# A hybrid layer step: two moved steps in the attention pipelines, and the last residual additions and stores put on other engines

## What was changed

- In the prompt's attention, ScalarE's `o_evac(t - 2)` moves from ahead of the exponentials and of `copy_pt(u)` to behind them.
- In the cross-attention, TensorE's `y_trans(i)` moves ahead of `x_values(i)`, and `y_values(i)` ahead of `x_trans(i + 1)`.
- At the end, VectorE does all residual additions, each behind its product, and GpSimd none. The reciprocal root lies in one buffer, `rstdp`, for all three chunks, so `pre_std` of the second and third chunk waits until VectorE has multiplied with the one before (`n_t`). The first chunk's products stand behind other additions of the down projection. The output goes in six stores of four slices each, issued by ScalarE, two of them within the third chunk's work, in place of seven issued by SyncE.

```diff
@@ -218,7 +218,7 @@
         def rstd_of(p, w):
             if p < P_MEM:
                 return g("rs")[:, cs(p)]
-            return g("frst")[:, 0:w] if p == P_MEM else g("sqa")[:, p - P_END, 0:w]
+            return g("frst" if p == P_MEM else "rstdp")[:, 0:w]
 
         def pre_sq(act, p, i, src, w):
 
@@ -233,6 +233,8 @@
             act.wait_ge(n_pc, 4 * p + 4)
             if p < P_MEM:
                 act.wait_ge(n_lo, 4 * p + 4)
+            if p > P_END:
+                act.wait_ge(n_t, 1 + p - P_END)
             r = rstd_of(p, w)
             alink(act, act_f(r, B[7][:, 0:w], ACT.Ln, bias=eps6[:, :] if p < P_END else 0.0, scale=1.0 / D))
             act_f(r, r, ACT.Exp, scale=-0.5).then_inc(n_std, 1)
@@ -584,12 +586,6 @@
                 sp.dma_start(g(f"cV{b % 2}")[:], cmv[b].rearrange("(t p) c -> p t c", p=P)).then_inc(ld_cv[b % 2], 16)
             weights(I_WX + 2, N_ITEMS)
 
-            for i, n in ((0, 2), (2, 2), (4, 2), (6, 2), (8, 2), (10, 1), (11, 1)):
-                c, k = i // 4, slice(i % 4 * 2, i % 4 * 2 + 2 * n)
-                sp.wait_ge(n_res, 4 * CH + i + n)
-                sp.dma_start(y_o[:, k, cs(c)], g("Hback")[:, k, cs(c)]).then_inc(y_out, 16)
-            sp.wait_ge(y_out, 16 * 7)
-
         @block.gpsimd
         def _(pool):
             pool.wait_ge(setup, 1)
@@ -635,13 +631,6 @@
 
             for n in range(I_WO + 4, N_ITEMS):
                 split(n, n % 4)
-
-            pool.wait_ge(ld["Hb0"], 16 * CH)
-            for i in range(4 * (CH - 1)):
-                c, k = i // 4, slice(i % 4 * 2, i % 4 * 2 + 2)
-                pool.wait_ge(p_t, 2 * CH + i + 1)
-                hb = g("Hback")[:, k, cs(c)]
-                pool.tensor_tensor(hb, hb, g("ACC")[:, k, cs(c)], ALU.add).then_inc(n_res, 1)
 
 
         @block.tensor
@@ -1154,11 +1143,11 @@
                     y_otrans(i - 1)
                 if i + 1 < DB:
                     y_scores(i + 1)
+                y_trans(i)
                 x_values(i)
-                y_trans(i)
+                y_values(i)
                 if i + 1 < DB:
                     x_trans(i + 1)
-                y_values(i)
             y_otrans(DB - 1)
 
             def up_unit(q, p0, s0, ready):
@@ -1564,11 +1553,11 @@
 
             for u in range(U):
                 t, h = divmod(u, H)
-                if h == 0 and t >= 2:
-                    o_evac(t - 2)
                 for v in coming(u):
                     exps(v)
                 copy_pt(u)
+                if h == 0 and t >= 2:
+                    o_evac(t - 2)
                 if h < 2 and t + 2 < NT:
                     qk_high(t + 2, h, B[7])
                 if h < 2 and t + 3 < NT:
@@ -1797,6 +1786,11 @@
                 gate(n)
                 hid_high(n)
 
+            def store_y(i):
+                c, k = i // 4, i % 4 * 2
+                act.wait_ge(n_res, 4 * CH + i + 2)
+                act.dma_start(y_o[:, k:k + 4, cs(c)], g("Hback")[:, k:k + 4, cs(c)]).then_inc(y_out, 16)
+
             act.wait_ge(f_up, 12 * NG)
             nc.scalar.preload_act_table_set("natural_log_exp_and_others")
             for c in range(CH):
@@ -1814,7 +1808,13 @@
                     for k in (2 * i, 2 * i + 1):
                         m = act_f(y[:, k, :], y[:, k, :], ACT.Copy, scale=vec[:, G_POSTF + k:G_POSTF + k + 1])
                     m.then_inc(f_yg, 1)
+                    if c == 2 and i == 2:
+                        store_y(0)
+                        store_y(2)
                 pre_std(act, P_END + c, NC)
+            for i in (4, 6, 8, 10):
+                store_y(i)
+            act.wait_ge(y_out, 32 * CH)
 
         @block.vector
         def _(dve):
@@ -2449,12 +2449,14 @@
                 dve.wait_ge(n_std, P_END + c + 1)
                 dve.wait_ge(f_yg, 4 * c + i % 4 + 2)
                 a, hb = ACC[:, k, cs(c)], g("Hback")[:, k, cs(c)]
-                TT(a, a, bc(rstd_of(P_END + c, NC).unsqueeze(1), [P, 2, NC]), ALU.mult).then_inc(p_t, 1)
-                if c == CH - 1:
-                    dve.wait_ge(p_t, 2 * CH + i + 1)
-                    dve.wait_ge(n_res, 4 * CH + 4 * (CH - 1))
-                    dve.wait_ge(ld["Hb0"], 16 * CH)
-                    TT(hb, hb, a, ALU.add).then_inc(n_res, 1)
+                m = TT(a, a, bc(g("rstdp")[:].unsqueeze(1), [P, 2, NC]), ALU.mult)
+                if i % 4 == 3:
+                    m.then_inc(n_t, 1)
+                    dve.wait_ge(n_t, 2 + c)
+                else:
+                    link(m)
+                dve.wait_ge(ld["Hb0"], 16 * CH)
+                TT(hb, hb, a, ALU.add).then_inc(n_res, 1)
 
             hidden(0)
             for gi in range(1, NG):
@@ -2463,9 +2465,9 @@
                     add_down(gi - 1, q, B[6 + q % 2])
             for q in range(3 * KT):
                 add_down(NG - 1, q, B[q % 6])
-                if q in (15, 16, 17, 18, 22):
-                    last_norm((15, 16, 17, 18, 22).index(q))
-            for i in range(5, 4 * CH):
+                if q in (15, 17, 18, 20):
+                    last_norm((15, 17, 18, 20).index(q))
+            for i in range(4, 4 * CH):
                 last_norm(i)
 
 def _consts():
```

## The program it belongs to

```python
def layer_step(...):
    hn = rms_norm(x, g_pre_mix)
    z, xbc, dt_raw, q, k, v = split(hn @ w_in)
    y_ssd = ...                                   # Mamba-2 scan, gated and normed, 512 columns
    # differential attention, 4 heads, block-causal
    o = diff_attention(rope(q), rope(k), v, lam)  # softmax 1 - lam * softmax 2, times v
    y_att = o * rsqrt(mean(o * o) + eps) * subln_w * (1 - lam_init)
    h = x + rms_norm(concat(y_ssd, y_att) @ w_out, g_post_mix)
    # cross-attention into 256 memory tokens, 4 heads of 256
    qx = rms_norm(h, g_pre_x) @ wq_x
    p = softmax(einsum('bqhd,bmhd->bhqm', qx, mem_k) / 16)
    ox = einsum('bhqm,bmhd->bqhd', p, mem_v)
    h = h + rms_norm(ox @ wo_x, g_post_x)
    # feed-forward, hidden 2816
    hn = rms_norm(h, g_pre_ffn)
    f = (silu(hn @ w_gate) * (hn @ w_up)) @ w_down
    return h + rms_norm(f, g_post_ffn)
```

## Baseline

| | |
|---|---|
| median of 3 runs | 1961.18 us (1960.05 to 1963.17) |
| the profiled execution | 1961.18 us, its span 1959.4 us |
| TensorE matmul busy | 1837.7 us (94%) |
| VectorE busy | 932.9 us (48%) |
| ScalarE busy | 542.2 us (28%) |
| GpSimd busy | 431.7 us (22%) |
| mean granted TensorE clock | 0.98 |
| chain that ended last | PE 78%, DVE 12%, ACT 5%, issue 4%, DMA 1% |

### Profiler output for the unedited kernel

The page is one execution under the profiler, slowest core; times in us unless marked ns, Lnnn a source line. Parts: engine busy times, 40 slices in busy tenths (PEclk is TensorE's granted clock), DMA queues, the critical chain, the costliest instruction groups (busy, mean ns, idle before and its releaser), DMA issues.

```text
span 1959.4 us, 28792 instructions
## 1 busy us (share of the span) xinstructions
PE 1837.7 (94%) x11950; PEld 1770.3 (90%) x11950; DVE 932.9 (48%) x1605; ACT 542.2 (28%) x1165; POOL 431.7 (22%) x211
## 2 busy tenths in 40 slices
PE   7999989999778898989899999999999999999996
PEld 7998979998677798977799899999999999999995
DVE  6853167575777538225536634233234233233246
ACT  6433212332765435114424610100100100100024
POOL 0000001113000032310232035314323333243133
PEclk9999999999899999999999999999999999999998
DMA  5143222222112421124311211101111111021032
GB/s 201 65 138 116 91 83 77 87 71 83 59 44 92 147 80 44 65 106 159 134 39 62 95 43 54 52 24 44 48 39 43 34 54 44 22 65 43 22 118 97
DMA packets 61966, 146.21 MB, mean 75 GB/s; under 512 B 4368, under 2 KB 34448, under 8 KB 60304
## 3 DMA queue, kind: packets, MB, share of 16 engines
q1 hardware_dynamic: 38736, 110.35, 16.5%
q10 hardware_dynamic: 23104, 34.06, 5.1%
HBM read 120.95 MB, written 23.44 MB: 74 GB/s over the span
## 4 chain that ended last, share of the span: by engine, by line
PE 78%; DVE 12%; ACT 5%; issue 4%; DMA 1%; SPq 1%; POOL 0%; ACTq 0%; POOLq 0%; DVEq 0%
PE bank L199 23%; PE bank L203 23%; PE bank L202 23%; PE bank L1128 2%; DVE at_sm L2123 1%; DVE NL L278 1%; DVE hid_l L2432 1%; DMA w_raw<-in_wall 1%; PE bank L764 1%; DVE acc L1893 1%; PE bank L823 1%; ACT E L1518 1%; PE bank L264 1%; DVE H L366 1%; DVE ATT L2140 1%
## 5 line engine op out<-in xcount | busy, mean ns | idle before, releaser
L202 PE MATMUL bank<-NL,w_hi 128*128 128x384 f32 x1800 | 608.4, 338 | 0.0
L199 PE MATMUL bank<-NH,w_hi 128*128 128x384 f32 x1608 | 547.7, 341 | 5.2 <-DVE xp L1870 2.8
L203 PE MATMUL bank<-NH,w_lo 128*128 128x384 f32 x1608 | 542.7, 338 | 0.0
L602 POOL TENSOR_TENSOR w_hi<-w_raw,one 128x1024 fp32r<-128x1024 f32 x82 | 159.9, 1950 | 929.9 <-PE bank L199 835.3
L202 PEld LDWEIGHTS bank<-NL,w_hi 128*128 128x128 f32 x1800 | 340.9, 189 | 2.3 <-issue 0.9
L199 PEld LDWEIGHTS bank<-NH,w_hi 128*128 128x128 f32 x1608 | 304.4, 189 | 7.8 <-issue 6.6
L203 PEld LDWEIGHTS bank<-NH,w_lo 128*128 128x128 f32 x1608 | 304.1, 189 | 0.0
L604 POOL TENSOR_TENSOR w_lo<-w_raw,w_hi 128x1024 fp32r<-128x1024 f32 x90 | 228.5, 2539 | 105.7 <-ACT w_hi L329 99.3
L2415 DVE TENSOR_TENSOR ACC<-ACC,bank 128x384 f32<-128x384 f32 x240 | 132.1, 554 | 119.7 <-PE bank L203 119.7
L199 PE MATMUL bank<-hid_h,w_hi 128*128 128x384 f32 x528 | 181.0, 343 | 5.9 <-DVE ACC L2415 5.2
L203 PE MATMUL bank<-hid_h,w_lo 128*128 128x384 f32 x528 | 177.4, 336 | 0.0
(11 more groups left out here) (354 smaller groups left out, 2783.0 us busy)
## 6 DMA issues: line engine op xcount, KB each, us to landing
w_raw<-in_wall SPq DMA_DIRECT2D x130, 512.0 KB, 3.3
cK<-in_cmk SPq DMA_DIRECT2D x8, 1024.0 KB, 7.3
cV<-in_cmv SPq DMA_DIRECT2D x8, 1024.0 KB, 4.9
H<-in_xT SPq DMA_DIRECT2D x5, 1536.0 KB, 12.3
scratch_h<-H ACTq DMA_DIRECT2D x3, 1536.0 KB, 6.0
Hback<-scratch_h ACTq DMA_DIRECT2D x3, 1536.0 KB, 10.6
Kb<-in_kc SPq DMA_DIRECT2D x8, 512.0 KB, 4.2
Vb<-in_vc SPq DMA_DIRECT2D x8, 512.0 KB, 5.0
```

The source lines that it names most:

```text
L199: m = mm(out, ah, bh, start=(i == 0), stop=False)
L202: mm(out, ah, bl, start=False, stop=False)
L203: m = mm(out, al, bh, start=False, stop=(i == n - 1))
L602: pool.tensor_tensor(whi[s][:], raw[s % 2][:], bc(one[:, 0:1], [P, WI]), ALU.mult).then_inc(w_hi, 1)
```

## Forecast, written ahead of the run

The prediction named no single bounding engine and costed three places: +7 us (prompt attention), -3 us (cross-attention), +2 us (end), together +6 us on 1961.2, so 1967 us, range 1962 to 1971.

## Measured

The kernel now needs 0.57% more time.

| | before | after |
|---|---|---|
| median of 15 runs | 1962.12 us | 1974.05 us |
| lowest, highest | 1957.71, 1972.62 us | 1969.66, 1978.94 us |
| the profiled execution | 1961.18 us, span 1959.4 us | 1970.56 us, span 1968.6 us |

The ratio after to before is 1.0057, 95% interval 1.0045 to 1.0069: on 1962.1 us that is 11.2 us more (8.8 to 13.5). The kernel became slower, and by more than the forecast 6 us; 1974.05 us lies above the range of 1962 to 1971.

A forecast was written before the change was run, and what follows sets the result against it.

The forecast's parts named there:

- the attention's term: Prompt attention: late evacuation makes scores 2.0 us late; 1.5 us lost in each of tiles 2 to 6, 7 us in all.
- The step on the cross-attention: Cross-attention: moved transposes save 0.6 us a turn, about 1.1 in the first, 1 us given back last; 3 us saved.
- The step on the end: End: second Ln waits for first chunk's products, last addition at 1957.6 instead of 1956.5, larger last store; 2 us lost.
- The other outcome that the forecast named, 1956 us: Whole kernel: TensorE's other waits absorb the evacuation, cross-attention saves 3 us, end 1 to 2 us; chance of faster 0.07.

## Looking back

### Why the forecast had the direction and missed the size

**What made the kernel slower.** The main cause is the evacuation of bank 7 that ScalarE does once for each query tile of the prompt's attention. It moved from a gap ahead of the exponentials to behind the exponentials and the copy of the probabilities. TensorE may turn the next query tile into that bank only when it is empty, so it now waits once in each of five tiles, 10.8 us in all and 2.44 us at the longest. With this move alone on the kernel before, the time went up by 10.6 us (ratio 1.0054, interval 1.0037 to 1.0071), against 11.2 us for the whole change; with this move alone taken out of the changed kernel the time came back to within 0.08% of before (interval -0.02% to +0.18%).

**The step that failed is the size of the attention's term.** The forecast had the right wait: TensorE's turn of the next query tile held up by the late evacuation. The scores came 2.0 us later, as reckoned (at tile 6, 10.2 us after the tile's first reduction and not 8.3 us). But the forecast took a loss of 1.5 us for each of five tiles and wrote 7 us for them, where five times 1.5 is 7.5. In timed runs the evacuation's move alone cost 10.6 us (7.3 to 13.9). Measured in the traces: 8.8 us in the changed kernel (2.1, 1.6, 1.3, 1.3 and 2.5 us for tiles 2 to 6) and 9.7 us with the move alone. Where the granted clock stayed at 1.00, a tile lost 1.3 to 1.5 us, about as forecast. The term that the forecast put at nothing is TensorE's clock: before, its granted share was at 1.00 in all five tiles; afterwards it was 0.84 to 0.93 in the tiles that lost more. In the changed kernel the three tiles with the lowered clock lost 2.3 us more than three times 1.3 us. At tile 6 the scores' later matmuls ran half as fast, soon after 2.44 us without work: pairs of matmuls of 384 columns start 0.32 us apart there, and 0.17 us apart before. With the evacuation half way, between the exponentials and the copy, the idle time was 1.56 us, the clock in that tile 1.00, and its loss 0.6 us; the whole kernel lost 3.5 us (1.0 to 6.1). That the clock is the whole of the difference between tiles is argued from these windows; no run held the clock fixed. The Trainium skill, "TensorE: Matmul & The Clock Gate", Part 1, says that the clock gate lets TensorE run at one of two rates, 2.4 or 1.2 GHz. The two spacings, 0.17 and 0.32 us, agree with it. A clock of 0.9 over a tile is then, as an estimate from that page's two rates, a tile that spent a fifth of its time at the lower one.

**The step on the cross-attention came within 0.5 us in the traces, by two misses that offset each other.** Moving the sample's transposes ahead was to save time in each turn and to give some back in the last. Forecast: 0.6 us a turn and 1.1 in the first saved, 1 us given back at the last, 3 us net. Measured: 0.7 us in each of five turns and 1.4 us in the one ahead of them saved, 2.6 us given back, 2.5 us net. So 1.0 us more was saved and 1.6 us more given back than forecast, and the near agreement of the sums is luck. The given-back part was mis-sized by the clock again: the last 32 matmuls of the prompt's values took 5.37 us at a clock of 0.68, and not 3.81 us, behind waits of 1.45 and 0.47 us. With only the sample's transposes moved they took 3.74 us, behind waits of 0.50 and 0.83 us, and the stage gave back 0.8 us.

**The step on the end was right: forecast 2 us, measured 2.2 us.** The second chunk's root waited for the first chunk's products because both lie in one buffer; it came about 2.5 us later, and TensorE then stood idle for 2.33 us. With a buffer for each chunk, in one trace, the end became 2.8 us shorter, and 0.6 us shorter than before the change. The last store took 1.1 us longer from the last addition to the end of the span (4.0 against 2.9 us), as estimated. What the change does gain there is small: with no additions on GpSimd, VectorE's products take their bare time. All instructions of that line, count, and ns of the shortest, median and longest, before:

```profile
L2452 DVE TENSOR_TENSOR ACC<-ACC,sqa x12: 946/1192/2558, 1925.5 to 1954.6; 128x768 f32<-128x768 f32 x12
```

And after:

```profile
L2452 DVE TENSOR_TENSOR ACC<-ACC,cst x12: 949/951/958, 1932.5 to 1962.6; 128x768 f32<-128x768 f32 x12
```

The Trainium skill, "SBUF — State Buffer", section "SBUF: two separate sides", says that a VectorE instruction with two SBUF inputs and a GpSimd one that reads SBUF need the same pair of ports, and that whichever starts first locks it for its whole length. These rows agree: products of 0.95 us stretched up to 2.56 us beside GpSimd's additions, and none was stretched without them.

**The other outcome that the forecast named, 1956 us, did not come.** It had TensorE's other waits absorb the late evacuation, and the end gain 1 to 2 us from GpSimd's missing additions. Of the 2.0 us by which the scores came later, 1.3 to 1.5 us stayed in each tile even at full clock, and the end lost 2.2 us. Scores, maximum and exponentials form a loop in these tiles: in the changed kernel's attention the exponentials waited 34.7 us for the maximum and the scores 12.3 us for the exponentials, so most of a delay of the scores comes back.

**The time itself.** The forecast 6 us became 8.5 us in the three changed parts of the traces, and 11.2 us (8.8 to 13.5) in the timed runs. There the evacuation's move alone has 10.6 us where 7 were forecast, and the other two parts together, with the evacuation left in its old place, 1.6 us (-0.4 to 3.5) where -1 was forecast. What the timed runs have beyond the traces, 0.3 to 5 us, is not placed. The profiled execution of the changed kernel, 1970.56 us, was one of its fastest, and its mean granted clock, 0.978, one of the highest: the 15 timed runs had 0.973 to 0.979, median 0.976, and 19 runs of the kernel before 0.978 to 0.982, median 0.979. That other executions lose more to the clock fits this, but how many us it makes wasn't shown. A range that ended 4 us above the sum was too narrow: stages that the change doesn't touch moved by 1.0 to 1.6 us between the two profiles alone.

### What to carry to other kernels

An evacuation that frees a bank belongs ahead of work that has slack, and not merely where its own engine is free: ask who waits for the buffer, and when. Price a new TensorE wait in two parts. At full clock, waits of 2.2 to 2.4 us once a tile lost 1.3 to 1.5 us here, and waits of some 1.5 us mostly 0.5 to 0.7 us. But the matmuls behind a wait can run at half clock for a while, and then waits of 1.9 to 2.4 us lost 1.6 to 2.5 us, so look at the granted clock of a narrow window. Before one small buffer is shared among pipelined chunks, check that the last reader of one chunk ends before the writer of the next wants to start; here the sharing cost 2.8 us at the end (one trace), as much as the reordered cross-attention gained (2.5 us).

### What was not expected of the hardware

TensorE's granted clock fell behind gaps that look harmless. At tile 6 of the changed kernel's attention the matmuls ran at the low level behind 2.44 us without work. In the cross-attention they did so behind two gaps of 1.45 and 0.47 us with two transposes between them (0.68 over the next 5.4 us). All three traces of kernels with both of the cross-attention's moves show this, with 0.68 to 0.72; with the sample's transposes moved alone the gaps were 0.50 and 0.83 us, and the clock stayed at 1.00. In the attention the place and the gap do not settle it. With the evacuation half way, behind gaps of 1.45 to 1.57 us it stayed at 1.00 in four tiles, and in the first of the five, behind 1.54 us, it fell (0.87 over the tile). With the same attention code, the first and second of the five tiles had 0.88 and 0.90 in one profile and 0.84 and 0.84 in another, and the fifth 0.93 in one and 1.00 in the other, behind gaps of 2.44 and 2.43 us. Without the late evacuation all five tiles had 1.00, in each of four traces.
